# Up projection of the first feed-forward block in high and low halves on TensorE

## What was changed

The 44 up slabs are split like those of the in-projection. ScalarE rounds each slab to `fwhi`, VectorE makes `fwlo` by subtraction, and the activations `hs0` hold a rounded part and a remainder side by side. For each of the eight tiles of a slab, TensorE multiplies `fwhi` by both parts at once (388 columns) and `fwlo` by the rounded part (194 columns). ScalarE copies the columns of the remainder out of PSUM (`lowc`), VectorE adds them to the others (`u_sum`), and GpSimd multiplies the sum by the norm's factors. There are 5 places for halves (RINGF); four low halves are made ahead of the boundary, the others two per round, two rounds ahead. To make room, 14 instead of 18 extra weight places are kept, a place is free once its low half is made, and the load of `rows` comes later. Left out below are the new semaphores' names and the waits on `rows`.

```diff
--- before.py
+++ after.py
@@ -21,8 +21,8 @@
 FT = DFF // P
 CH = 64
 RING = 8
-MORE = 18
-UNDER_X = 14
+MORE = 14
+RINGF = 5
 HALVES = 4
 EARLY = 4
 
@@ -159,6 +159,8 @@
         place, before, _ = PLACES[n]
         if before is not None and split_order(before) is not None:
             sp.wait_ge(*k.lo_ready(before))
+        elif before is not None and U0 <= before < D0:
+            sp.wait_ge(k.f_low, before - U0 + 1)
         elif before is not None and U1 <= before < D1:
             r, step = last_round((before - U1) // 4), (before - U1) % 4
             for j in range(4):
@@ -167,8 +169,6 @@
             sp.wait_ge(k.slab_used, before + 1)
         elif n == MORE0:
             sp.wait_ge(k.slab_used, N_IN)
-        elif n == MORE0 + UNDER_X:
-            sp.wait_ge(k.y_done, 2 * NG)
         sp.dma_start(k.raw[place], k.d_slabs[n * P:(n + 1) * P, :]).then_inc(k.raw_loaded[place], 16)
 
     def x_tiles(*tiles):
@@ -195,8 +195,10 @@
     sp.dma_start(k.nsink[:, :], k.d_sinks.to_broadcast([NQ, 16])).then_inc(k.late_loaded, 16)
     sp.dma_start(k.amask[:, :], k.d_amask).then_inc(k.late_loaded, 16)
     sp.dma_start(k.colmask[:, :], k.d_colmask.to_broadcast([P, NW])).then_inc(k.late_loaded, 16)
-    sp.dma_start(k.rows[:, :], k.d_rows.to_broadcast([OUT, DM])).then_inc(k.late_loaded, 16)
     for n in range(U0, N_SLABS):
+        if n == KV0 + RING + MORE:
+            sp.wait_ge(k.slab_used, KV0)
+            sp.dma_start(k.rows[:, :], k.d_rows.to_broadcast([OUT, DM])).then_inc(k.rows_loaded, 16)
         slab(n)
     for half in range(2):
         sp.wait_ge(k.final_done, half + 1)
@@ -223,10 +225,16 @@
             before = k.stream_sums[:, 0:width] if c > 1 else k.sqs[:, 0, 0:width]
             pool.tensor_tensor(k.stream_sums[:, 0:width], before, k.sqs[:, c, 0:width], ALU.add).then_inc(k.bsq_added, 1)
 
-    pool.wait_ge(k.slab_used, U0)
+    add_squares(0, NU)
+    for p in range(FT):
+        q = p % 2
+        pool.wait_ge(k.u_sum, p + 1)
+        if p == 0:
+            pool.wait_ge(k.rstd_done, 3)
+        pool.tensor_tensor(k.u[q][:, :, :], k.u[q][:, :, :], mid(k.rpre[:, 0:NU], 2), ALU.mult).then_inc(k.u_done, 1)
+    pool.wait_ge(k.slab_used, D0)
     pool.memset(k.o2[:, :, NQ:P], 0.0).then_inc(k.padded, 1)
     pool.memset(k.hs1[:, :, :, GW:32], 0.0).then_inc(k.padded, 1)
-    add_squares(0, NU)
     add_squares(1, NV)
     for i, n in enumerate((4, 2, 1)):
         pool.wait_ge(k.h1sq_done, 2)
@@ -268,6 +276,8 @@
     def slab_ready(n):
         if split_order(n) is not None:
             pe.wait_ge(*k.lo_ready(n))
+        elif U0 <= n < D0:
+            pe.wait_ge(k.f_low, n - U0 + 1)
         else:
             place, _, held = PLACES[n]
             pe.wait_ge(k.raw_loaded[place], 16 * held)
@@ -433,7 +443,7 @@
         slab_ready(n)
         for m in order:
             if m in free:
-                pe.wait_ge(k.u_done, free[m])
+                pe.wait_ge(k.u_sum, free[m])
             last = pe.matmul(ps[:, m, 0:width], weights(n, m), src, start=start, stop=False)
         last.then_inc(k.slab_used, 1)
 
@@ -492,11 +502,17 @@
 
     post_squares(0, NU)
     keep_clock(WARM[1], 7, 256).then_inc(k.warmed, 1)
-    up = lambda n, c, bank: pe.matmul(ps[:, bank, 0:NU], weights(n, c), k.hs0[:, c, :], start=(c == 0), stop=(c == KT - 1))
+
+    def up(n, c, bank):
+
+        s, w = (n - U0) % RINGF, slice(c * P, (c + 1) * P)
+        pe.matmul(ps[:, bank, 0:2 * NU], k.fwhi[s][:, w], k.hs0[:, c, :, :], start=(c == 0), stop=False)
+        return pe.matmul(ps[:, bank, 0:NU], k.fwlo[s][:, w], k.hs0[:, c, 0, :], start=False, stop=(c == KT - 1))
+
     first_slabs([(U0 + j, j, up) for j in range(4)], k.part_done, 0, lambda step: step == KT and pre_squares(0, NU), 1)
     for p in range(2, FT):
         if p >= 3:
-            pe.wait_ge(k.u_done, p - 2)
+            pe.wait_ge(k.u_sum, p - 2)
         for v in range(2):
             slab(U0 + 2 * p + v, 2 * (p % 3) + v, up)
     last_up = [2 * (p % 3) + v for p in range(FT - 3, FT) for v in range(2)]
@@ -913,22 +929,49 @@
         act.wait_ge(k.sq_summed, 2 * t + 1)
         rsqrt(k.rpost[:, 0:width], ps[:, 0, 256:256 + width]).then_inc(k.rstd_done, 1)
 
+    def up_high(i):
+
+        place, _, held = PLACES[U0 + i]
+        act.wait_ge(k.raw_loaded[place], 16 * held)
+        if i >= RINGF:
+            act.wait_ge(k.slab_used, U0 + i - RINGF + 1)
+        act.activation(k.fwhi[i % RINGF][:, :], k.raw[place], ACT.Copy).then_inc(k.f_high, 1)
+
     def next_parts(t, name, off, dst, h0, width):
 
         for c in range(KT):
             act.wait_ge(k.h_done, KT * t + c + 1)
-            act.activation(dst[:, c, :], k.h[:, c, h0:SEQ], ACT.Copy, scale=col(k, name, off + c)).then_inc(k.part_done, 1)
+            part = dst[:, c, :] if t else dst[:, c, 0, :]
+            act.activation(part, k.h[:, c, h0:SEQ], ACT.Copy, scale=col(k, name, off + c)).then_inc(k.part_done if t else k.f_part, 1)
             if t:
                 act.activation(k.hq[:, c, :], k.h[:, c, SEQ - P:SEQ], ACT.Copy, scale=col(k, "b_pre", c)).then_inc(k.hq_done, 1)
             act.activation(k.sqs[:, c, 0:width], k.h[:, c, h0:SEQ], ACT.Square).then_inc(k.bsq_done, 1)
         act.wait_ge(k.sq_summed, 2 * t + 2)
         rsqrt(k.rpre[:, 0:width], ps[:, 7, 0:width]).then_inc(k.rstd_done, 1)
 
+    for i in range(RINGF):
+        up_high(i)
     mix_squares(0, U0, NU)
     next_parts(0, "f_pre", 0, k.hs0, W0, NU)
 
+    def low_columns(p):
+        act.wait_ge(k.slab_used, U0 + 2 * p + 2)
+        if p >= 2:
+            act.wait_ge(k.u_sum, p - 1)
+        b = 2 * (p % 3)
+        act.activation(k.lowc[p % 2][:, :, :], ps[:, b:b + 2, NU:2 * NU], ACT.Copy).then_inc(k.lowc_done, 1)
+
+    def f_silu(p):
+        act.wait_ge(k.fconv_done, 2 * p + 1)
+        act.activation(k.cv[p % 2][:, 0, :], k.cv[p % 2][:, 0, :], ACT.Silu).then_inc(k.fsilu_done, 1)
+
     for p in range(FT):
         q = p % 2
+        low_columns(p)
+        if p:
+            f_silu(p - 1)
+        if 2 * p + 5 < 2 * FT:
+            up_high(2 * p + 5)
         act.wait_ge(k.u_done, p + 1)
         if p >= 2:
             act.wait_ge(k.f_prod_done, p - 1)
@@ -936,8 +979,9 @@
             tile = p + v * FT
             act.activation(k.cv[q][:, v, :], k.u[q][:, v, 2:NU], ACT.Identity, bias=col(k, "f_convb", tile),
                            scale=col(k, "f_conv", 2 * 2 * FT + tile)).then_inc(k.ftap0_done, 1)
-        act.wait_ge(k.fconv_done, 2 * p + 1)
-        act.activation(k.cv[q][:, 0, :], k.cv[q][:, 0, :], ACT.Silu).then_inc(k.fsilu_done, 1)
+        if 2 * p + 6 < 2 * FT:
+            up_high(2 * p + 6)
+    f_silu(FT - 1)
     act.preload_act_table_set(EXP_SET)
 
 
@@ -1281,6 +1325,18 @@
     add_gate_squares(NG - 1)
     norm_y(NG - 1)
 
+    def up_low(i):
+        dve.wait_ge(k.f_high, i + 1)
+        dve.tensor_tensor(k.fwlo[i % RINGF][:, :], k.raw[PLACES[U0 + i][0]], k.fwhi[i % RINGF][:, :], ALU.subtract).then_inc(k.f_low, 1)
+
+    for i in range(HALVES):
+        up_low(i)
+
+    def low_part(c):
+        dve.wait_ge(k.f_part, c + 1)
+        dve.scalar_tensor_tensor(out=k.hs0[:, c, 1, :], in0=k.h[:, c, W0:SEQ], scalar=col(k, "f_pre", c), in1=k.hs0[:, c, 0, :],
+                                 op0=ALU.mult, op1=ALU.subtract).then_inc(k.part_done, 1)
+
     def boundary(t, w_post, off, h0, width):
         dve.wait_ge(k.rstd_done, 2 + 2 * t)
 
@@ -1296,9 +1352,12 @@
             dve.tensor_tensor(k.h[:, c, h0:SEQ], k.h[:, c, h0:SEQ], k.mix[:, c, 0:width], ALU.add).then_inc(k.h_done, 1)
             if c + 1 < KT:
                 scaled(c + 1)
+            if t == 0 and c:
+                low_part(c - 1)
+        if t == 0:
+            low_part(KT - 1)
 
     boundary(0, "a_post", 0, W0, NU)
-    dve.wait_ge(k.rstd_done, 3)
 
 
     def f_product(p):
@@ -1309,10 +1368,13 @@
 
     for p in range(FT):
         q, b = p % 2, 2 * (p % 3)
-        dve.wait_ge(k.slab_used, U0 + 2 * p + 2)
-        dve.tensor_tensor(k.u[q][:, :, :], ps[:, b:b + 2, 0:NU], mid(k.rpre[:, 0:NU], 2), ALU.mult).then_inc(k.u_done, 1)
+        dve.wait_ge(k.lowc_done, p + 1)
+        dve.tensor_tensor(k.u[q][:, :, :], ps[:, b:b + 2, 0:NU], k.lowc[q][:, :, :], ALU.add).then_inc(k.u_sum, 1)
         if p:
             f_product(p - 1)
+        if p + 2 < FT:
+            up_low(2 * p + 4)
+            up_low(2 * p + 5)
         dve.wait_ge(k.u_done, p + 1)
         for s in (1, 2):
             for v in range(2):
...
@@ -1559,18 +1623,21 @@
                     k.yn = sb(s3, "yn", [P, OUT_K, NU])
 
 
-            k.rows = sb(st, "rows", [OUT, DM])
             k.nsink, k.amask, k.colmask = sb(st, "nsink", [NQ, 16]), sb(st, "amask", [NQ, NV]), sb(st, "colmask", [P, NW])
             k.rpost = sb(st, "rpost", [P, NU])
             k.raw += [sb(st, f"more{i}", [P, DM])[:, :] for i in range(MORE)]
             k.sqs, k.mix = sb(st, "sqs", [P, KT, NU]), sb(st, "mix", [P, KT, NU])
+            with ExitStack() as s2:
```

(17 more changed lines are left out.)

## The computation

```python
D_MODEL, D_FF, FFN_CONV, SEQ = 1024, 2816, 3, 512

def rmsnorm(x, w):
    return x * lax.rsqrt(jnp.mean(x * x, axis=-1, keepdims=True) + EPS) * w

def conv_ffn(h, up, conv_w, conv_b, down):
    u = causal_dwconv(h @ up, conv_w, conv_b)      # up: 1024 x 5632, 3 taps
    gate, val = jnp.split(u, 2, axis=-1)
    return (jax.nn.silu(gate) * val) @ down        # down: 2816 x 1024

...
    h = h + rmsnorm(mix, a_norm_post[i])
    ffn = conv_ffn(rmsnorm(h, f_norm_pre[i]), f_up[i], f_conv_w[i], f_conv_b[i], f_down[i])
    h = h + rmsnorm(ffn, f_norm_post[i])
```

## Baseline

| | |
|---|---|
| time, median of 3 runs | 645.61 us (644.26 to 756.55) |
| profiled execution, its own time | 645.28 us |
| span of its slowest core (core 2) | 643.4 us (cores: 640.5 to 643.4) |
| granted TensorE clock, mean of core 2 | 0.992 |
| busy in the span: TensorE, VectorE, ScalarE, GpSimd | 97%, 50%, 40%, 2% |
| first up matmul, last up matmul begins | 315.0 us, 431.6 us |
| 325 to 432 us: TensorE busy, VectorE, ScalarE | 107.0 of 107, 47.4, 30.0 us; DMA 210 GB/s |
| 579 to 595 and 595 to 611 us: DMA | 336 and 340 GB/s |

### One profiled run, no edit

One profiled execution on the slowest core, in us unless ns is written; L12 is line 12 of the kernel. 1 busy time (PEld: TensorE's weight loads), 2 busy tenths in 40 slices (PEclk: granted clock), 3 DMA queues, 4 the chain that ended last, 5 costly groups with the idle time before them and its releaser, 6 DMA issues.

```text
span 643.4 us, 10168 instructions; the slowest of 8 cores (640.5 to 643.4 us)
## 1 busy us (share of the span) xinstructions
PE 623.7 (97%) x3963; PEld 528.4 (82%) x3963; DVE 318.5 (50%) x733; ACT 255.7 (40%) x566; POOL 11.0 (2%) x26
## 2 busy tenths in 40 slices
PE   7999799999999999999999999999999999999995
PEld 5798689898989888899999999999999988433341
DVE  3787868677686867500344444441003272224352
ACT  5574673746656463400532222221005252134341
POOL 0000000000000000000200000000001100000000
PEclk8999989999999999999999999999999999999999
DMA  8834333442626151879977767666663662889970
GB/s 233 289 102 166 108 122 98 131 141 88 177 79 203 39 193 35 254 266 335 339 229 199 200 197 202 198 204 208 198 200 129 192 201 74 296 279 337 340 247 17
DMA packets 37801, 121.42 MB, mean 189 GB/s; under 512 B 4408, under 2 KB 8698, under 8 KB 37754
## 3 DMA queue, kind: packets, MB, share of 16 engines
q1 hardware_dynamic: 33482, 116.50, 57.9%
q10 hardware_dynamic: 4272, 4.28, 2.5%
HBM read 120.43 MB, written 0.33 MB: 188 GB/s over the span
## 4 chain that ended last, share of the span: by engine, by line
PE 91%; DVE 4%; ACT 2%; DMA 1%; issue 1%; SPq 0%; DVEq 0%
PE ps L495 18%; PE ps L437 12%; PE ps L266 9%; PE ps L655 9%; PE ps L258 7%; PE ps L260 7%; PE ps L259 7%; PE ps L679 3%; PE ps L594 2%; PE ps L522 2%; PE ps L515 2%; PE ps L446 2%; PE ps L360 1%; PE ps L342 1%; PE ps L429 1%; DMA raw<-in_slabs 1%
## 5 line engine op out<-in xcount | busy, mean ns | idle before, releaser
L258 PE MATMUL ps<-hs,whi 128*128 128x512 f32 x192 | 78.8, 411 | 0.0
L260 PE MATMUL ps<-hs,wlo 128*128 128x512 f32 x192 | 75.8, 395 | 0.0
L259 PE MATMUL ps<-hs,whi 128*128 128x512 f32 x192 | 75.8, 395 | 0.0
L495 PE MATMUL ps<-hs,more 128*128 128x194 f32 x448 | 74.7, 328 | 0.1
L495 PEld LDWEIGHTS ps<-hs,more 128*128 128x128 f32 x448 | 73.7, 189 | 0.7 <-ACT hs L920 0.6
L1107 DVE SCALAR_TENSOR_TENSOR cacc<-xbc,par,cacc 128x511 f32<-128x511 f32 (+3 forms) x96 | 63.8, 666 | 5.9 <-ACT cacc L790 3.6
L266 PE MATMUL ps<-hw,raw 128*128 128x194 f32 (+1 forms) x384 | 66.2, 328 | 0.0
L266 PEld LDWEIGHTS ps<-hw,raw 128*128 128x128 f32 x384 | 64.1, 189 | 0.6
L655 PE MATMUL ps<-more,hs 128*32 128x512 f32 (+1 forms) x384 | 51.6, 540 | 1.5 <-DVE hs L1442 1.5
L1290 DVE SCALAR_TENSOR_TENSOR mix<-ps,par,rpost 128x194 f32<-128x194 f32 (+1 forms) x16 | 6.6, 410 | 93.2 <-ACT rpost L729 93.2
L437 PE MATMUL ps<-f,more 128*128 128x192 f32 x288 | 47.0, 326 | 0.0
(11 more groups left out here) (226 smaller groups left out, 919.8 us busy)
## 6 DMA issues: line engine op xcount, KB each, us to landing
more<-in_slabs SPq DMA_DIRECT2D x112, 512.0 KB, 6.8
raw<-in_slabs SPq DMA_DIRECT2D x104, 512.0 KB, 5.7
csb<-cs_scratch ACTq DMA_DIRECT2D x8, 514.0 KB, 5.2
h<-in_x SPq DMA_DIRECT2D x8, 256.0 KB, 8.7
par<-in_par SPq DMA_DIRECT2D x1, 306.0 KB, 10.1
rows<-in_rows SPq DMA_DIRECT2D x1, 256.0 KB
out<-down SPq DMA_DIRECT2D x2, 128.0 KB, 2.3
wdt<-in_wdt SPq DMA_DIRECT2D x1, 128.0 KB, 3.8
```

Source lines behind the costliest of these rows:

```text
L258: pe.matmul(ps[:, bank, :], wh, k.hs[:, c, 0, :], start=(c == 0), stop=False)
L259: pe.matmul(ps[:, bank, :], wh, k.hs[:, c, 1, :], start=False, stop=False)
L260: return pe.matmul(ps[:, bank, :], wl, k.hs[:, c, 0, :], start=False, stop=(c == KT - 1))
L495: up = lambda n, c, bank: pe.matmul(ps[:, bank, 0:NU], weights(n, c), k.hs0[:, c, :], start=(c == 0), stop=(c == KT - 1))
```

## Expected

VectorE was to become the limit: 20 rounds at 4.7 us and the start end the last up slab about 10 us earlier; with 1 to 2 us for lost weight places, 8 to 9 us less, 637 us, 80% range 627 to 650.

## On the chip

The edit cost 1.6% of the run time.

The kernel with the change is slower: its ratio to the kernel before is 1.0155, with a 95% interval of 1.0136 to 1.0175, or 655.0 to 655.6 us against 644.3 to 645.6 us. (Executions in which cores of one die were disturbed, such as 678 us, are left out of every comparison.) The profiled execution took 655.61 us, its slowest core's span was 653.7 us, and all eight cores lie between 650.4 and 653.7 us.

The account below looks back on a forecast made before the run.

Parts of the forecast that it names:

- the step that failed: Up projection rounds: GpSimd's scaling runs beside VectorE's subtractions and may lengthen them, no size given; a round takes 4.7 us.
- TensorE's saving: Up projection: 0.26 us in place of 0.33 per product, rounds from 5.3 to 4.1-4.4 us, 20 us less over 22 rounds.
- The narrow matmul at full price: Up projection rival: 194-column matmul costs as much as two passes, adding 60 us, 705 us; slower by over 2%: chance 0.13.
- VectorE's load: Up projection rounds: two added subtractions of 1.22 us make VectorE the limit, 4.8 us by durations, perhaps 4.5 with overlap.
- The pause at the start: Round 0, after the boundary: low halves of slabs 4 and 5 are made only there, TensorE idle some 2 us.
- The weight places: Where the last weights stream in: the four weight places that are gone may cost 1 to 2 us.

## Looking back

### Why the prediction was wrong

The prediction said 637 us, 8 to 9 us less than before; the kernel takes 655.3 us, 10 us more. A round below is one gate slab and one value slab; there are 22.

**The main cause, and the step that failed.** The prediction let GpSimd's scaling run beside VectorE's two subtractions as something that "may lengthen them", gave it no size, and took 4.7 us for a round. A round took 5.7 us. GpSimd's scaling and VectorE's subtractions of two operands in SBUF held each other up. In every second round the scaling took 3.27 us instead of 1.0, longer by the time of VectorE's two subtractions, which ran at full pace; in the others VectorE was held and its two subtractions took 3.10 instead of 2.35. The scaling is on the loop's path: ScalarE's taps wait for it, and behind them in ScalarE's order stand the rounding of the next slab and the copy of the next low columns, which VectorE waits for. With nothing changed but that, from the fifth slab on, the subtraction read one operand from PSUM, the scaling took 0.94 to 1.01 us throughout, a round 4.61 us and the kernel 635.3 us. The collision costs 20.0 us, more than the whole change could bring.

The Trainium skill, page "SBUF — State Buffer", section "SBUF: two separate sides", states that VectorE with two SBUF inputs and a GpSimd instruction that reads SBUF contend for one shared port pair, that the pair "is an exclusive lock, not a bandwidth split", and that the loser fully blocks. The trace agrees on the block: 3.27 us is the scaling's own 1.0 plus 2.3, the time of two subtractions. The same section of the Trainium skill has whichever instruction starts first keep the pair until it is done. By the starts in the records that did not come out: the scaling's record starts 0.1 us ahead of the subtraction's in both kinds of round, and in one of them it was held, through two subtractions and not one; the measurement decides. An estimate from this rule of the Trainium skill, page "SBUF — State Buffer", and the 1.22 us of one subtraction would have been up to 1.2 us of delay for the scaling, where the prediction had none.

**TensorE's saving: right in kind, mis-sized.** For each tile of a slab, one matmul of 388 columns and one of 194 replace two passes. The prediction took 0.26 us for this pair, by columns from the 512-column matmul, and 4.1 to 4.4 us for a round. In the run with the PSUM operand the pair starts every 0.29 us and the round takes 4.61. Against the 0.33 us of the two passes, 352 pairs save 15 us, not 20. (At 0.26 us it would have been about 25; the prediction's 20 goes with a round of 4.4 us.)

**The narrow matmul at full price: did not happen.** The strongest rival in the prediction put 0.33 us on the 194-column matmul and 705 us on the kernel. It started 0.20 us after the 388-column one, and the next 388-column one 0.09 us after it.

**VectorE's load: a little too high, and not the limit.** Forecast were 4.8 us a round by durations, 4.5 with overlap. With the scaling moved to VectorE as well, it ran without a gap at 4.81 us; less the 0.48 us that the scaling adds there, its own share is 4.33 us, below TensorE's 4.61. VectorE's work would not have been the limit, which the prediction thought it would be.

**The pause at the start: right in kind, too small.** Some 2 us of idle TensorE were forecast before slab 4 (the fifth), for its low half. In the run with the PSUM operand TensorE waited 2.0 us for low halves in the first rounds, 1.3 us of it before slab 4. The first up matmuls waited another 1.5 us for the remainders of the activations, which the boundary's eight new subtractions make; the prediction named these and gave them no time.

**The weight places: no cost.** 1 to 2 us were set for having 4 places less. From the down projection to the end the kernels before and after take 211.6 and 211.7 us, and the one with the PSUM operand, whose up projection ends 20 us earlier than that of the kernel after, 211.7 too.

Without the collision the time would have come close to the 637 predicted: 635.3 us measured with the PSUM operand, whose results are meaningless, and 637.8 us with the scaling on VectorE, which computes the whole result. That is in part luck, as errors of either sign cancel: a round of 4.61 us set by TensorE in place of 4.7 set by VectorE, 3.5 us at the start in place of 2, and nothing for the weight places in place of 1 to 2.

### What to carry to other kernels

Moving a small elementwise step to an idle GpSimd is no relief when VectorE at that moment runs long instructions with two SBUF operands: add VectorE's run of such instructions to the step's time, and if something waits for the step, leave it on VectorE. Here 0.48 us of VectorE's time did better than 1.0 us of an engine that was 98% idle before, by 17.5 us. When a trace shows one instruction with one shape at two durations, look at what another engine does meanwhile before counting anyone's work.

### What was not expected of the hardware

Which of the two is held, GpSimd's scaling or VectorE's subtractions, changed from round to round in the kernel after, though the scaling's record starts some 0.1 us ahead of the subtraction's in both (372.02 and 372.13; 378.31 and 378.41). A product of VectorE with two SBUF operands runs just before in both (from 371.87 and 378.15 us). What decides it was not tried.

TensorE's clock fell as well. In the kernel after TensorE paused for about 2 us before 380.5 us, ran pairs of matmuls at 0.29 us until 381.7, and then at about half the pace, 0.54 us:

```profile
381.07 0.25 PE L510 MATMUL ps<-hs,fwlo 128*128 128x194 f32 x1
381.16 0.36 PE L509 MATMUL ps<-hs,fwhi 128*128 128x388 f32 x1
...
382.69 0.58 PE L509 MATMUL ps<-hs,fwhi 128*128 128x388 f32 x1
383.07 0.37 PE L510 MATMUL ps<-hs,fwlo 128*128 128x194 f32 x1
383.23 0.58 PE L509 MATMUL ps<-hs,fwhi 128*128 128x388 f32 x1
```

From 381.8 to 385.2 us the granted clock was 0.51, the lower of its two levels (1.2 GHz), and 0.95 over the stage. This did not cause the loss: TensorE is not in the chain of waits there, and of two pairs of rounds, one long scaling to the next, that from 360.67 us took 11.35 us at a granted clock of 1.00 and the one before it 11.38 us at 0.92. The pair at 1.00 also has a pause of 1.9 us, before 369.17 us, so not every such pause was followed by a fall. Once the scaling was no longer held, the clock was 1.00 over the stage.
